# Halo tokens loaded by columns and scaled after the projection, with the loads and the head of the kernel reordered

**Trace summary.** The page is one execution under the profiler, slowest core; times in us unless marked ns, Lnnn a source line. Parts: engine busy times, 40 slices in busy tenths (PEclk is TensorE's granted clock), DMA queues, the critical chain, the costliest instruction groups (busy, mean ns, idle before and its releaser), DMA issues.

```text
span 321.8 us, 4089 instructions; the slowest of 8 cores (317.3 to 321.8 us)
## 1 busy us (share of the span) xinstructions
PE 301.9 (94%) x1609; PEld 250.9 (78%) x1609; DVE 204.2 (63%) x250; ACT 168.8 (52%) x257; POOL 16.1 (5%) x33
## 2 busy tenths in 40 slices
PE   8689978999999999899999999999999999999990
PEld 4587755766899887898888888888888888888880
DVE  0765556989786966767666666656566555555335
ACT  3667345795748333575644555455445555553231
POOL 1112112210000000000000000000000000000001
PEclk9999999999999999999999999999999999999997
DMA  6999899967844450816755445444544444510003
GB/s 191 265 299 299 254 329 306 326 210 254 281 196 176 207 196 2 303 64 259 269 216 198 195 171 184 175 183 179 180 173 181 180 182 182 205 53 0 0 2 130
DMA packets 15061, 61.58 MB, mean 191 GB/s; under 512 B 2193, under 2 KB 2577, under 8 KB 12226
## 3 DMA queue, kind: packets, MB, share of 16 engines
q1 hardware_dynamic: 15042, 61.32, 54.5%
HBM read 60.27 MB, written 1.05 MB: 191 GB/s over the span
## 4 chain that ended last, share of the span: by engine, by line
PE 75%; DMA 10%; DVE 7%; ACT 3%; issue 2%; POOL 1%; SPq 0%; DVEq 0%; ACTq 0%
PE ps L997 23%; PE ps L999 12%; PE ps L251 11%; PE ps L250 11%; PE ps L252 10%; DMA xfold<-in_x_fold 8%; PE ps L943 3%; PE ps L977 2%; DMA x_ext<-in_x_ext 2%; ACT junk L438 2%; DVE w_lo L246 1%; DVE eo L665 1%; PE ps L985 1%; PE ps L911 1%; DVE x_ext L644 1%
## 5 line engine op out<-in xcount | busy, mean ns | idle before, releaser
L246 DVE TENSOR_TENSOR w_lo<-w_raw,w_hi 128x1024 fp32r<-128x1024 f32 (+1 forms) x56 | 92.0, 1643 | 48.3 <-ACT w_hi L541 29.8
L997 PE MATMUL ps<-xf,w_hi 128*128 128x512 f32 x320 | 113.8, 398 | 0.0
L999 PE MATMUL ps<-xf,w_lo 128*128 128x256 f32 x320 | 89.8, 281 | 0.0
L997 PEld LDWEIGHTS ps<-xf,w_hi 128*128 128x128 f32 x320 | 60.1, 188 | 14.7
L999 PEld LDWEIGHTS ps<-xf,w_lo 128*128 128x128 f32 x320 | 60.4, 189 | 0.8
L627 ACT ACTIVATE g<-ps 128x256 f32<-128x256 f32 x44 | 16.3, 374 | 49.9 <-PE ps L999 48.5
L533 ACT ACTIVATE w_hi<-w_raw 128x2048 fp32r<-128x2048 f32 x22 | 41.9, 1902 | 0.0
L250 PE MATMUL ps<-xT_hi,w_hi 128*128 128x290 f32 (+2 forms) x96 | 31.9, 333 | 3.9 <-DVE w_lo L246 2.3
L250 PE MATMUL ps<-w_hi,h_hi 128*128 128x512 f32 x88 | 34.5, 392 | 0.0
L251 PE MATMUL ps<-w_lo,h_hi 128*128 128x512 f32 x88 | 34.5, 392 | 0.0
L252 PE MATMUL ps<-w_hi,h_lo 128*128 128x512 f32 x88 | 34.3, 389 | 0.0
(11 more groups left out here) (122 smaller groups left out, 378.1 us busy)
## 6 DMA issues: line engine op xcount, KB each, us to landing
w_raw<-in_w SPq DMA_DIRECT2D x22, 1024.0 KB, 6.1
w_raw<-in_w SPq DMA_DIRECT2D x22, 512.0 KB, 4.0
xfold<-in_x_fold SPq DMA_DIRECT2D x8, 1024.0 KB, 14.2
w_raw<-in_wz SPq DMA_DIRECT2D x12, 512.0 KB, 12.5
wo_raw<-in_wo SPq DMA_DIRECT2D x8, 512.0 KB, 9.6
x_ext<-in_x_ext SPq DMA_DIRECT2D x2, 512.0 KB, 5.3
wfour_raw<-in_wfour SPq DMA_DIRECT2D x2, 512.0 KB, 13.8
xm<-in_x_own SPq DMA_DIRECT2D x1, 1024.0 KB, 11.6
```

The lines of the kernel that those rows point to most:

```text
L246: return nc.vector.tensor_tensor(out, whole, hi.bitcast(F32), ALU.subtract)
L997: nc.tensor.matmul(out.rearrange("p n q t -> p (n q t)"), hi[:, k, :], xf[:, k, :, :, :].rearrange("p n q t -> p (n q t)"), start=(k == 0) ...
L999: ins = nc.tensor.matmul(out[:, :, 0, :], lo[:, k, :], xf[:, k, :, 0, :], start=False, stop=(k == KT - 1))
```

**Timings so far.**

| What | Value |
|---|---|
| Time before, median of 3 runs | 324.67 us (322.88 to 338.68) |
| Profiled execution, its own time | 323.56 us |
| Its span, slowest core / all cores | 321.8 us / 317.3 to 321.8 us |
| TensorE busy (PE) | 301.9 us, 94% of the span |
| VectorE (DVE) / ScalarE (ACT) / GpSimd (POOL) busy | 204.2 / 168.8 / 16.1 us |
| Chain that ended last, by engine | PE 75%, DMA 10%, DVE 7%, ACT 3%, issue 2% |
| DMA over the span | 61.58 MB, mean 191 GB/s |

**Reference program.**

```python
def rmsnorm(x, g):
    y = xf * lax.rsqrt(jnp.mean(xf * xf, axis=-1, keepdims=True) + EPS)
    return (y * g.astype(jnp.float32)).astype(x.dtype)
...
        xn = rmsnorm(x, g_mix[l])
        z = xn @ w_in[l]
        b_gate = z[..., 0:c0]
        c_gate = z[..., c0:2 * c0]
        h = z[..., 2 * c0:3 * c0]
        u_f = z[..., 3 * c0:3 * c0 + FOURIER_DIM]
        u_p = z[..., 3 * c0 + FOURIER_DIM:]
        y_a = short_gated_conv(b_gate, c_gate, h, w_conv[l])
        y_b = fourier_mix(u_f, w_fourier[l])
        y_c = multiscale_pool(u_p, w_pool[l], pool_scale[l])
        y = jnp.concatenate([y_a, y_b, y_c], axis=-1)
        x = x + y @ w_out[l]
        x = x + swiglu(rmsnorm(x, g_ffn[l]), w1[l], w3[l], w2[l])
    return rmsnorm(x, g_final)
```

**Change tried.** The host now gives the halo tokens by columns (`x_cols`, features on partitions), 308 of them with 4 repeated so that both convolution pieces have the same length. They are multiplied by `g_mix` and split straight away, and projected without the factor 1/rms. Their squares are summed by VectorE and by a product with ones; the factor is spread over all partitions by a product with a diagonal matrix. VectorE multiplies it in where it takes the projections out of PSUM: once for pooling, squared for c, once more on the convolution's sum. The convolution projections read 2 x 132 (c, h) or 2 x 130 (b) columns. Four projections stand ahead of transform(0), then transform(j) and z(j + 4) follow in turn; the first loads wait on the landing of earlier ones. The pooling product and the Fourier mixing use plain fp32 in place of three fp32r products. TensorE begins with 20 small products with ones. At the end, the last quarter of the output is scaled and stored by ScalarE. Placement of tiles and semaphores, which follow from that, are left out of the diff.

```diff
+    rs_ps = ps[:, 3, :]
...
             if i == 0:
-                sp.wait_ge(etr, 1)
+                sp.wait_ge(ersb, 2)
...
+        def x_load(part):
+            k = slice(4 * part, 4 * part + 4)
+            sp.dma_start(x_raw[:, k, :], t["x_cols"][:, k, :]).then_inc(ext_ld[part], 16)
...
-        ext_load(0)
-        sp.dma_start(g_row[:, :], t["g_mix"]).then_inc(g_ld, 16)
-        sp.dma_start(ident[:, :], t["ident"]).then_inc(ident_ld, 16)
-        for e in range(1, ET):
-            ext_load(e)
+        x_load(0)
         w_load(0)
+        x_load(1)
+        sp.wait_ge(ext_ld[0], 16)
+        w_load(1)
+        sp.wait_ge(w_ld[0], 16)
+        w_load(2)
+        sp.wait_ge(ext_ld[1], 16)
         fold_load(0)
         trig_load(0)
-        w_load(1)
+        w_load(3)
         fold_load(1)
-        w_load(2)
         trig_load(1)
+        w_load(4)
         fold_load(2)
-        w_load(3)
-        fold_load(3)
...
+        w_load(5)
+        fold_load(3)
+        w_load(6)
         fold_load(4)
+        wf_load(0)
+        w_load(7)
+        fold_load(5)
+        wf_load(1)
...
-        for n in range(2):
-            for b in range(2):
-                cols = slice(b * 512, (b + 1) * 512)
-                sp.wait_ge(o_done, 2 * n + b + 1)
-                sp.dma_start(t["out"][n * P:(n + 1) * P, cols], xm[:, n, cols]).then_inc(out_st, 16)
+        for n, b in ((0, 0), (0, 1), (1, 0)):
+            cols = slice(b * 512, (b + 1) * 512)
+            sp.wait_ge(o_done, 2 * n + b + 1)
+            sp.dma_start(t["out"][n * P:(n + 1) * P, cols], xm[:, n, cols]).then_inc(out_st, 16)
...
+        nc.gpsimd.tensor_tensor(rs_e[:, :], ss_e[:, :], minus_half[:, 0:1].broadcast_to([P, ET]), ALU.pow).then_inc(ers, 1)
...
-        def ext_hi(e):
-            act.wait_ge(etr, e + 1)
-            nc.scalar.activation(xT_hi[:, :, e * P:e * P + EROWS[e]], turned(ZB + 2 * (e % 2))[:, :, 0:EROWS[e]],
-                                 ACT.Copy).then_inc(ehi, 1)
...
+        def x_hi(k):
+            act.wait_ge(ext_ld[k // 4], 16)
+            if k == 0:
+                act.wait_ge(gcol_ld, 16)
+            nc.scalar.activation(xT_hi[:, k, :], x_raw[:, k, :], ACT.Copy, scale=g_col[:, k:k + 1]).then_inc(ehi, 1)
+        def x_squares():
+            for half in range(2):
+                k = slice(4 * half, 4 * half + 4)
+                nc.scalar.activation(sq[:, k, :], x_raw[:, k, :], ACT.Square, scale=D ** -0.5).then_inc(esq, 1)
+        def spread_rs():
+            act.wait_ge(ersb_mm, 1)
+            nc.scalar.activation(rs_b[:, :], rs_ps[:, 0:COLS], ACT.Copy).then_inc(ersb, 1)
+            nc.scalar.activation(rs2_b[:, :], rs_ps[:, 0:COLS], ACT.Square).then_inc(ersb, 1)
+        def first_tap(i):
+            q = Z[i][1]
+            if q == 0:
+                act.wait_ge(conv_ld, 64)
+            act.wait_ge(z_out, i + 1)
+            nc.scalar.activation(X[:, :, :], u[:, :, 0:BW], ACT.Copy, scale=wconv[:, q, 0:1]).then_inc(tap0, 1)
...
+        nc.scalar.activation(first[:, :], xfold[:, 0, 0, D:D + 1], ACT.Square)
+        for k in range(4):
+            x_hi(k)
         w_split(0)
-        for e in range(1, ET):
-            ext_hi(e)
+        for k in range(4, KT):
+            x_hi(k)
+        w_split(1)
+        w_split(2)
+        x_squares()
         fold_square(0)
-        w_split(1)
+        w_split(3)
+        trig_scaled(0)
         fold_square(1)
+        spread_rs()
         for i in range(NF):
-            trig_scaled(i)
-            w_split(i + 2)
-            if i == 5:
-                act.wait_ge(mix_mm, 1)
-                nc.scalar.activation(mix_hi[:, :, :, :], mix_ps, ACT.Copy).then_inc(mix_h, 1)
-            if Z[i][0] == HZ:
-                z_out(i)
-            if Z[i][0] == BZ:
-                conv_hi(Z[i][1])
-            if i == 0:
-                z_out(0)
-            if Z[i + 1][0] != HZ:
-                z_out(i + 1)
+            if i:
+                trig_scaled(i)
+            w_split(i + 4)
+            if Z[i + 2][0] == HZ:
+                first_tap(i + 2)
+            if Z[i + 2][0] == BZ:
+                conv_hi(Z[i + 2][1])
             if i + 2 < NF:
                 fold_square(i + 2)
-            if i in (3, 4):
-                pool_means(i - 3)
-            elif i == 5:
-                wp_split()
-                wf_split(0)
-            elif i == 6:
-                act.wait_ge(pr_done, 1)
-                nc.scalar.activation(pr_hi[:, :, :], pr[:, :, :], ACT.Copy).then_inc(prh, 1)
-                wf_split(1)
-        w_split(10)
...
+        act.wait_ge(o_gain, 1)
+        act.wait_ge(ors, 2)
+        nc.scalar.activation(xm[:, 1, 512:D], xm[:, 1, 512:D], ACT.Copy, scale=rs_o[:, 1:2]).then_inc(o_last, 1)
...
-        def ext_lo(e):
-            dve.wait_ge(ehi, e + 1)
-            cols = slice(e * P, e * P + EROWS[e])
-            split_lo(xT_lo[:, :, cols], turned(ZB + 2 * (e % 2))[:, :, 0:EROWS[e]], xT_hi[:, :, cols]).then_inc(elo, 1)
+        def x_lo(k):
+            dve.wait_ge(ehi, k + 1)
+            nc.vector.scalar_tensor_tensor(out=xT_lo[:, k, :], in0=x_raw[:, k, :], scalar=g_col[:, k:k + 1],
+                                           in1=xT_hi[:, k, :].bitcast(F32), op0=ALU.mult, op1=ALU.subtract).then_inc(elo, 1)
+        def x_sum():
+            dve.wait_ge(esq, 2)
+            for n, k in enumerate((4, 2, 1)):
+                dve.wait_ge(eadd, n)
+                nc.vector.tensor_tensor(sq[:, 0:k, :], sq[:, 0:k, :], sq[:, k:2 * k, :], ALU.add).then_inc(eadd, 1)
+        def x_mean():
+            dve.wait_ge(ess_mm, 1)
+            nc.vector.tensor_tensor(ss_e[:, :], rs_ps[:, 0:ET], eps[:, 0:1].broadcast_to([P, ET]), ALU.add).then_inc(ess, 1)
+        def x_diag():
+            dve.wait_ge(ers, 1)
+            dve.wait_ge(ident_ld, 16)
+            nc.vector.tensor_tensor(diag[:, :, :], ident[:, :].unsqueeze(1).broadcast_to([P, ET, P]),
+                                    rs_e[:, :].unsqueeze(2).broadcast_to([P, ET, P]), ALU.mult).then_inc(ediag, 1)
...
-        def z_out(i):
+        def evacuate(i):
             kind, q = Z[i]
-            if kind == HZ:
-                dve.wait_ge(z_act, CT + q + 1)
+            if kind == POOLZ:
+                dve.wait_ge(ersb, 1)
+                dve.wait_ge(z_mm, i + 1)
+                nc.vector.tensor_tensor(pu[:, q, 0:DUP], z_bank(i)[:, 0:DUP], rs_b[:, 0:DUP], ALU.mult)
+                nc.vector.tensor_tensor(pu[:, q, DUP:EXT], z_bank(i)[:, DUP + 4:COLS], rs_b[:, DUP + 4:COLS], ALU.mult
+                                        ).then_inc(z_out, 1)
+            elif kind == CZ:
+                dve.wait_ge(ersb, 2)
+                dve.wait_ge(z_mm, i + 1)
+                if q:
+                    dve.wait_ge(z_out, i - 1)
+                nc.vector.tensor_tensor(c_sb[:, :, :], z_bank(i), conv_cols(rs2_b[:, :], CZ), ALU.mult).then_inc(z_out, 1)
+            elif kind == HZ:
+                dve.wait_ge(z_out, i)
                 dve.wait_ge(z_mm, i + 1)
                 if q:
                     dve.wait_ge(tap2, q)
-                nc.vector.tensor_tensor(u[:, :], z_bank(i, CW), c_sb[:, :], ALU.mult).then_inc(z_dve, 1)
-            elif kind == BZ:
+                nc.vector.tensor_tensor(u[:, :, :], z_bank(i), c_sb[:, :, :], ALU.mult).then_inc(z_out, 1)
+            else:
                 for tap, (before, done) in enumerate(((tap0, tap1), (tap1, tap2))):
                     dve.wait_ge(before, q + 1)
-                    nc.vector.scalar_tensor_tensor(out=X[:, :], in0=u[:, tap + 1:tap + 1 + BW],
-                                                   scalar=wconv[:, q, tap + 1:tap + 2], in1=X[:, :], op0=ALU.mult,
+                    nc.vector.scalar_tensor_tensor(out=X[:, :, :], in0=u[:, :, tap + 1:tap + 1 + BW],
+                                                   scalar=wconv[:, q, tap + 1:tap + 2], in1=X[:, :, :], op0=ALU.mult,
                                                    op1=ALU.add).then_inc(done, 1)
                 dve.wait_ge(tap2, q + 1)
+                nc.vector.tensor_tensor(X[:, :, :], X[:, :, :], conv_cols(rs_b[:, :], BZ), ALU.mult).then_inc(tap_rs, 1)
+                dve.wait_ge(tap_rs, q + 1)
                 dve.wait_ge(z_mm, i + 1)
...
+                for o0, side, at, n in ((0, 0, 0, P), (P, 1, 0, P - 1), (OWN - 1, 1, BW - 1, 1)):
+                    ins = nc.vector.tensor_tensor(yc[:, q % 2, o0:o0 + n], z_bank(i)[:, side, at:at + n], X[:, side, at:at + n],
+                                                  ALU.mult)
...
         nc.vector.memset(ones[:, :], 1.0).then_inc(consts_set, 1)
-        dve.wait_ge(g_mm, 1)
-        for e in range(ET):
-            ext_norm(e)
-        ext_lo(0)
+        for k in range(4):
+            x_lo(k)
         w_split(0)
-        for e in range(1, ET):
-            ext_lo(e)
+        for k in range(4, KT):
+            x_lo(k)
+        w_split(1)
+        w_split(2)
+        x_sum()
+        w_split(3)
+        x_mean()
         fold_sum(0, 0)
```

(150 more changed lines are left out.)

208 lines of the change are left out of this document (76 added, 132 removed).

**After the run.** The edit saved 1.4% of the run time.

The changed kernel took 319.63 us in the median of 5 runs, the kernel before 323.82 us in 5: the ratio is 0.9856, with a 95% interval from 0.9814 to 0.9899, so it is faster by about 4.7 us. A second set of runs gave 0.9816 (0.9719 to 0.9913). The profiled execution took 318.14 us against 323.56 us, its span is 316.3 us against 321.8 us, and the mean span of the eight cores is 314.9 us against 319.7 us. Executions in which cores of a die show a lower granted clock (0.81 to 0.93) are left out of every ratio; of the kernel that is here called "weights of z(3) first" too few others were left for one.

A forecast was written before the change was run, and what follows sets the result against it. The prediction took the kernel, up to about 118 us, as bound first by the chain readying the halo tokens, then by loads. Gains of 6 + 2 + 2.6 - 0.7 + 0.7, about 10.6 us, gave 314 us, range 308 to 321.

The forecast's parts named there:

- The first product 6 us sooner: Kernel start: norm and transposes leave the way to the projection's first product, from 17.59 to near 11.5 us, 6 us gained.
- That these 6 us stay: From the first product on: the 6 us gained at the start enter the sum in full.
- Four projections ahead cover the load waits: TensorE from 40 to 80 us: four projections ahead of the transform recover 2 of 4.4 us idle.
- Narrower convolution projections: Convolution projections: 264 columns in place of 290 save 0.012 us on each of 216 products, 2.6 us.
- Plain fp32: Pooling and mixing: four passes for three cost TensorE about 0.7 us more, but take splits away from ScalarE and VectorE.
- The end: Kernel end: the reordered end, where the last two norm passes stand for 1.33 and 0.66 us, gives about 0.7 us.
- The counter-case: Start: loads held back, folded tokens 15 us later, transform starves, 329 us; no own chance, slower by over 2% 0.04.

The follow-up runs named there:

- weights of z(3) first: Changed kernel with the fourth projection's weights in their own place, loaded and split ahead of the first folded load; no ratio, mean span 314.3 us.

**Why the time came out as it did.**

The prediction was 10.6 us less; it became 4.7 us (ratio 0.9856, from 0.9814 to 0.9899). The direction was right, and so was the first step, the earlier first product, and 319.63 us lies inside the predicted range of 308 to 321 us. But the sum is more than double of what came, because one of its steps does not hold: that the earlier start would last.

**The main cause of the measured outcome.** The first product of the projections starts 6.1 us sooner on the mean of the eight cores (17.2 to 11.1 us; 17.59 to 11.30 us on core 6, the slowest), since a load by columns and two splits stand ahead of it and not a norm and three transposes. But 2.7 us of that are lost again up to the end of the twelfth projection, which comes only 3.4 us sooner (89.6 to 86.2 us), while the prediction counted on 4.6 us more there from fewer waits and narrower projections. Between these two points TensorE now waits 3.8 us in place of 1.0 us, 2.2 us of it ahead of the fourth projection, whose weights land behind folded tokens; the products for the sums and the spreading of 1/rms add 1.7 us, and the transforms take 0.8 us more; the projections themselves take 2.6 us less. Behind that point two smaller gains follow: the kernel before waits 1.3 us on the mean for the split of the Fourier result, where the changed one does its pooling product, and the end is 0.7 us shorter; pooling, mixing and what stands between take 0.6 us more. On the mean span that makes 4.8 us (319.7 to 314.9 us).

**Why taking the losses away did not bring the time back.** The stage is fed by a queue that is full: on core 6 the DMA share is 0.96 to 0.99 from 10 to 80 us at 249 to 329 GB/s, and up to 60 us 16.6 MB were moved, 16.8 MB in the kernel before. The first load of folded tokens is issued at 11.13 us in place of 3.38 us there, since it is held back until the halo tokens have landed. The tokens of the seventh transform are taken up at 59.3 us in place of 56.0 us on the mean of the cores, and the sixth transform starts at 64.3 us in place of 61.4 us. The kernel is faster because two more projections are done by then, not because the transforms come sooner. When the work for 1/rms was left out, the first transform started at 28.2 us (31.3 and 30.0 us in two executions of the changed kernel), the projections ended at 85.7 us as in the changed kernel (86.2 and 85.4; the first product came 0.4 to 0.5 us later than there), and the idle of TensorE behind the first transform's start grew from 0.8 and 1.1 to 2.6 us: time that is gained at the head turns into waiting for loads. With the weights of the fourth projection loaded first, the head was 0.7 to 2 us shorter and the idle 0.8 to 1.1 us more; the stage ended at 85.6 us. With five of the eight folded loads halved on top of that it ended at 84.0 us (ratio 0.9739, from 0.9640 to 0.9839), and without 1/rms too at 82.4 us (0.9744, from 0.9693 to 0.9794). Halved loads with the late head gave 85.4 us, no more than the better of the two executions of the changed kernel. So there are two limits side by side, the late head and the loads, and neither alone is worth more than about a microsecond.

By the Trainium skill (HBM Reference, Specifications (TRN2)) two cores that share an HBM stack get about 358 GB/s each when both stream. No run here shows one core alone; from 42 to 66 us the changed kernel's eight cores moved 319 to 332 GB/s each at DMA shares of 0.98 to 1.00, somewhat below that, which agrees with a load stream near its limit. The kernel before moved 318 to 333 GB/s there.

The steps of the prediction, one by one, on core 6:

- **The first product 6 us sooner, near 11.5 us: right,** 11.30 us.
- **That these 6 us stay: the step that failed.** From the first product to the end of the projections the kernel before took 75.74 us (17.59 to 93.33 us), the changed one 76.35 us (11.30 to 87.65 us), though each of its convolution projections is narrower; on the mean of the cores it is 72.4 and 75.1 us. The sum treated what lies behind the first product as fixed work. It is paced by loads, and it also got work that the sum put at nothing: products for the sums and the spreading of 1/rms, 0.69 and 1.22 us by their records, and up to 1.2 us of waiting for the diagonal once the rest is fast.
- **Four projections ahead cover the load waits, 2 us: 1.1 us, and on the mean a loss.** The idle fell from 4.36 to 3.30 us on this core, but in the kernel before core 6 had by far the most of it (the others 0 to 1.3 us); on the mean of eight cores there was 1.0 us to recover, and it grew to 3.8 us. The waits moved from between the transforms to ahead of the fourth projection, 2.89 us, whose weights reuse the first slot and land at 24.3 us, behind 1 MB of folded tokens.
- **The clock was left out: 2.1 us on this core.** After those 2.89 us of idle TensorE's granted clock was at its lower level, 1.2 GHz in place of 2.4: the fourth projection took 5.45 us, one as wide takes 3.34 us later. With products that fill the gap it took 3.2 us. Only some cores lose it: 0.9 us on the mean of one execution and 0.3 us in another. Filling the gap made the kernel no faster beyond its interval (0.9832, from 0.9771 to 0.9893). By the Trainium skill (TensorE: Matmul & The Clock Gate, What's actually happening) the array's clock has these two levels and goes by how busy it has been; these rows agree.
- **Narrower convolution projections, 2.6 us: 2.2 us.** One transform and one projection take 6.37 in place of 6.62 us, nine times.
- **Plain fp32, 0.7 us more: 0.5 us.** Pooling 2.83 in place of 2.49 us, mixing 1.54 in place of 1.42 us.
- **The end, 0.7 us: 0.9 us.** From the first residual of the attention output to the end 202.7 in place of 203.6 us.
- **The counter-case,** that the loads are held back one behind another, the transform starves and the kernel takes 329 us, did not come in that size: the folded tokens came 1 us late on this core and 3.2 us on the mean, not 15. But its mechanism is there: in the first 20 us a core moved 4.6 MB in place of 5.4 MB on the mean. The sum had to be limited by it, and was not.

Two things stay open. No run issues the folded tokens as early as before, so how much the holding back costs by itself is not shown. And on core 6 the factor for the sixth transform's table is ready on GpSimd at 56.57 us, while ScalarE scales the table only at 65.24 us: ScalarE's program has the squares of the seventh transform's tokens and four means of the pooling ahead of it, 4.4 us from 60.79 us on. TensorE is idle for 0.4 us there on this core and 0.5 us on the mean, and 1.1 us without the work for 1/rms; another order on ScalarE was not tried.

**What to carry to other kernels.**

Before an earlier start is booked as a gain, look for the next point where the work waits for a load in a queue that is already full, and count the bytes that must have landed by then: the lead up to there can only be kept as other work done ahead. Read a wait on all cores before booking it: the slowest core may be the only one that has it. Read the idle of an engine together with the DMA share: small idle says that compute and loads are in balance, not that loads have room. And where two limits stand side by side, take away both in one run before saying that either is worth nothing.

**What was not expected of the hardware.**

- Load order weighed more than the time of issue: a 512 KB load issued 3.2 us sooner took 12.59 us to land and came no sooner.
- A load of 4 KB took 6.24 us at the start of the kernel, issued at 0.75 us beside a 616 KB and a 512 KB one on another queue, and ScalarE's first work waited for it. The next issue, which waits for the 616 KB one, came at 6.84 us, so that one had landed sooner only by about 0.2 us and little was lost.
- The clock can fall within the work: after 3.48 us of idle the first products of the first projection took 0.14 us each, from 12.30 us on 0.26 us, and from 15.62 us 0.14 us again. The fourth projection, after 2.89 us of idle, had 0.22 us for each product from the second to the last. In another execution of the same kernel the fourth projection was slow in part after 1.83 us of idle on one core, and at the full clock after 2.16 us on another.
- Cores of one execution reach the first product up to 3.4 us apart (10.42 and 13.79 us in one execution with the weights of the fourth projection loaded first; 1.7 and 3.0 us apart in the two of the changed kernel). Variants that differ by less than that have to be compared over all cores.
